# The causal convolution's sample rows computed on GpSimd instead of VectorE

**Profiler page.** How to read it: one execution, slowest core, us unless ns; L and a number is a source line. 1 busy time by engine, 2 the same in 40 slices (tenths; PEclk the granted TensorE clock), 3 DMA queues, 4 the chain that set the end, 5 groups by cost and what they waited for, 6 DMA issues and landing times.

```text
span 2143.9 us, 40449 instructions
## 1 busy us (share of the span) xinstructions
PE 2064.7 (96%) x14517; PEld 1958.8 (91%) x14517; DVE 1247.2 (58%) x2293; ACT 901.2 (42%) x1647; POOL 165.7 (8%) x293
## 2 busy tenths in 40 slices
PE   6989999879998999999999999999999999999997
PEld 5956999769996777999999999999999999999997
DVE  5324988626666899875665545554455554445553
ACT  5423443434444333436444544543344443344443
POOL 6300000021112121001000000000000000000012
PEclk8997999879998999999999999999999999999999
DMA  8352456257776898455655555555555555555573
GB/s 232 93 113 40 122 133 172 66 163 237 239 240 197 267 327 271 133 143 155 191 156 148 146 156 139 155 147 147 157 143 151 153 142 156 149 145 157 144 207 110
DMA packets 545492, 350.54 MB, mean 164 GB/s; under 512 B 15122, under 2 KB 524346, under 8 KB 545007
## 3 DMA queue, kind: packets, MB, share of 16 engines
q1 hardware_dynamic: 518480, 263.55, 45.7%
q0 software_dynamic: 25824, 84.55, 12.4%
q10 hardware_dynamic: 1088, 1.05, 0.1%
HBM read 338.91 MB, written 10.83 MB: 163 GB/s over the span
## 4 chain that ended last, share of the span: by engine, by line
PE 67%; DVE 1%; ACT 0%; issue 0%; POOL 0%; POOLq 0%; DVEq 0%; ACTq 0%
PE psG L1380 21%; PE psG L1381 21%; PE psG L1382 20%; PE psS L1377 2%; PE psM L1380 1%; PE psM L1382 1%; PE psM L1381 1%; PE psM L1374 0%; PE psG L1374 0%; DVE stat L1186 0%; DVE OL L1249 0%; ACT L L752 0%; PE psT L1374 0%; DVE L L1181 0%; DVE L L1182 0%
## 5 line engine op out<-in xcount | busy, mean ns | idle before, releaser
L916 DVE TENSOR_TENSOR WL<-RAW,WH 128x512 fp32r<-128x512 f32 (+1 forms) x996 | 673.2, 691 | 642.9 <-ACT WH L551 641.3
L551 ACT ACTIVATE WH<-RAW 128x512 fp32r<-128x512 f32 (+1 forms) x996 | 615.7, 628 | 850.8 <-PE psG L1382 806.1
L1380 PE MATMUL psG<-XH,WH 128*128 128x320 f32 (+1 forms) x2688 | 854.5, 318 | 8.3 <-ACT iwT L629 5.3
L1381 PE MATMUL psG<-XL,WH 128*128 128x320 f32 (+1 forms) x2688 | 843.3, 314 | 0.0
L1382 PE MATMUL psG<-XH,WL 128*128 128x320 f32 (+1 forms) x2688 | 841.4, 313 | 0.0
L1380 PEld LDWEIGHTS psG<-XH,WH 128*128 128x128 f32 x2688 | 511.5, 190 | 40.1 <-issue 31.3
L1381 PEld LDWEIGHTS psG<-XL,WH 128*128 128x128 f32 x2688 | 511.8, 190 | 1.1
L1382 PEld LDWEIGHTS psG<-XH,WL 128*128 128x128 f32 x2688 | 511.8, 190 | 0.0
L1380 PE MATMUL psG<-MH,WH 128*128 128x320 f32 x960 | 297.9, 310 | 0.3 <-DVE ML L1349 0.3
L1382 PE MATMUL psG<-MH,WL 128*128 128x320 f32 x960 | 296.6, 309 | 0.0
L1381 PE MATMUL psG<-ML,WH 128*128 128x320 f32 x960 | 296.6, 309 | 0.0
(11 more groups left out here) (354 smaller groups left out, 1704.2 us busy)
## 6 DMA issues: line engine op xcount, KB each, us to landing
RAW<-in_w_in SPq DMA_DIRECT2D x160, 512.0 KB, 5.3
RAW<-in_w_ffn_down SPq DMA_DIRECT2D x96, 512.0 KB, 4.8
RAW<-in_w_ffn_gate SPq DMA_DIRECT2D x88, 512.0 KB, 4.9
RAW<-in_w_ffn_up SPq DMA_DIRECT2D x88, 512.0 KB, 4.6
kst<-in_cache_k POOLq DMA_DIRECT2D x64, 512.0 KB, 4.5
vst<-in_cache_v POOLq DMA_DIRECT2D x64, 512.0 KB, 5.9
RAW<-in_w_out SPq DMA_DIRECT2D x32, 512.0 KB, 4.8
RAW<-in_w_attn_br SPq DMA_DIRECT2D x16, 512.0 KB, 4.9
```

The source lines that it names most:

```text
L551: act.activation(WH[:, s % 2, 4 * r:4 * r + 4, c], RAW[:, s, 4 * r:4 * r + 4, c], ACT.Copy).then_inc(hi_done, 1)
L916: dve.tensor_tensor(WL[:, s, k, c], RAW[:, s, k, c], WH[:, s % 2, k, c].bitcast(F32), ALU.subtract).then_inc(lo_done, 1)
L1380: pe.matmul(out, WH[:, s % 2, k], hi, start=start, stop=False)
L1381: pe.matmul(out, WH[:, s % 2, k], lo, start=False, stop=False)
```

**Timings so far.**

- time, median of 3: 2144.13 us (2141.44 to 2153.07)
- profiled execution, its own time: 2145.37 us
- span of its profile: 2143.9 us
- PE busy: 2064.7 us (96%)
- PEld busy: 1958.8 us (91%)
- DVE busy: 1247.2 us (58%)
- ACT busy: 901.2 us (42%)
- POOL busy: 165.7 us (8%)

**Reference program.**

```python
def conv_branch(u, ctx, w_dw, b_dw, ln_g, ln_b, w_b):
    full = jnp.concatenate([ctx.astype(u.dtype), u], axis=1)
    y = lax.conv_general_dilated(full, w_dw[:, None, :], window_strides=(1,), padding='VALID',
                                 dimension_numbers=('NWC', 'WIO', 'NWC'),
                                 feature_group_count=CONV_CH) + b_dw
    y = jax.nn.silu(layernorm(y, ln_g, ln_b))
    return y @ w_b, full[:, -CONV_CTX:]
```

**Change tried.** The sample rows leave VectorE. GpSimd makes them after its last value page: for each channel tile four quarters of 16 rows, each a product over 31 taps (128x496) and a tree of five additions (128x240, 128, 64, 32, 16), which leave 16 rows in yg; then it adds the bias, waits until VectorE has finished the tile's prompt rows, copies the 64 rows into ub and adds them to the running sums. Every one of its 215 steps waits for the one before by a semaphore. VectorE keeps the taps of the prompt rows, their last addition and their running sums, spread over the same weight splits in 33 steps for a tile where it had 35. The running sums have a buffer of their own, and TensorE waits for GpSimd too before it multiplies them by ones, with one matmul over 320 columns in place of two over 256 and 64. The diff, without the order in which buffers are placed:

```diff
--- before.py
+++ after.py
@@ -172,7 +172,7 @@
     ("vs", [NS, CC], F32, ST_V, ST_GA),
     ("Ss", [NS, LS], F32, ST_INDEX, ST_SOFTMAX), ("Ws", [NS, LS], F32, ST_INDEX, ST_SOFTMAX),
     ("m8s", [NS, 8], F32, ST_INDEX, ST_CZ),
-    ("L", [P, B // 2, LW], F32, ST_CZ, ST_GA), ("ya", [P, 2, SEQ], F32, ST_GA, ST_WA), ("yp", [P, NS // 2, CW], F32, ST_GA, ST_WA),
+    ("L", [P, B // 2, LW], F32, ST_CZ, ST_GA), ("ya", [P, 2, SEQ], F32, ST_GA, ST_WA), ("yp", [P, NS // 4, CW], F32, ST_GA, ST_WA), ("ysum", [P, NQ], F32, ST_GA, ST_NORM), ("yg", [P, NS], F32, ST_GA, ST_WA),
     ("pairM", [NS, LW], F32R, ST_SOFTMAX, ST_SOFTMAX), ("sel", [NS, B // 2, ROWS], F32R, ST_SOFTMAX, ST_SOFTMAX),
     ("PTn", [NS, B // 2, ROWS], F32, ST_SOFTMAX, ST_GA),
     ("osb", [P, 2, 4 * P], F32, ST_GA, ST_WA),
...
@@ -275,9 +275,10 @@
     uss = T["uss"]
     utok, ustok, ya, yp_, csq, crt, SGB, sq2, rf, gt, ut, at2, ytok = (
         T[x] for x in ("utok", "ustok", "ya", "yp", "csq", "crt", "SGB", "sq2", "rf", "gt", "ut", "at", "ytok"))
-    CONV = CW + 4
+    CONV = CW + 2
     sqa = T["sqa"]
-    ysum, csa = [ub[:, 0, NQ:NQ + SEQ], ub[:, 1, NQ:NQ + NS]], csq[:, 0, :]
+    POOLED = CT * 27 - 1
+    ysum, yg, csa = T["ysum"], T["yg"], csq[:, 0, :]
 
     nothing = zer[:, 0:4 * IH].rearrange("p (k n) -> p k n", k=4)
 
@@ -502,11 +503,32 @@
                 v_pages(g)
 
 
+            steps = 0
+
+            def step(ins):
+                nonlocal steps
+                ins.then_inc(va_sm, 1)
+                steps += 1
+                pool.wait_ge(va_sm, steps)
+
+            for c in range(CT):
+                for n in range(4):
+                    past = bass.AP(tensor=ub, offset=c * UW + UP + n * (B // 4) * (CTX + Q), ap=[[CT * UW, P], [CTX + Q, B // 4], [1, Q], [1, CW]])
+                    step(pool.tensor_tensor(yp_[:].rearrange("p (b q) w -> p b q w", q=Q), past,
+                                            wdw[:, c, None, None, :].to_broadcast([P, B // 4, Q, CW]), ALU.mult))
+                    for half, rest in ((16, 15), (8, 8), (4, 4), (2, 2)):
+                        step(pool.tensor_tensor(yp_[:, :, 0:rest], yp_[:, :, 0:rest], yp_[:, :, half:half + rest], ALU.add))
+                    step(pool.tensor_tensor(yg[:, NS // 4 * n:NS // 4 * n + NS // 4], yp_[:, :, 0], yp_[:, :, 1], ALU.add))
+                step(pool.tensor_scalar(yg[:], yg[:], prm[:, R_BDW + c:R_BDW + c + 1], None, ALU.add))
+                pool.wait_ge(yc_done, c + 1)
+                step(pool.tensor_copy(ub[:, c, SEQ:NQ], yg[:]))
+                if c:
+                    step(pool.tensor_tensor(ysum[:, SEQ:NQ], yg[:], ysum[:, SEQ:NQ] if c > 1 else ub[:, 0, SEQ:NQ], ALU.add))
+            assert steps == POOLED
+
             for c in range(1, CT):
                 pool.wait_ge(cs_sq, c + 1)
-                if c > 1:
-                    pool.wait_ge(va_sm, c - 1)
-                pool.tensor_tensor(csa, csq[:, c, :], csa, ALU.add).then_inc(va_sm, 1)
+                step(pool.tensor_tensor(csa, csq[:, c, :], csa, ALU.add))
 
             pool.wait_ge(cl_dn, CT)
             for i, (a, b) in enumerate([(0, 4), (4, KT)]):
@@ -1204,30 +1226,20 @@
                 if w < CW:
                     z, x, tap = ya[:, w % 2, :], ub[:, c, w:w + SEQ], wdw[:, c, w:w + 1]
                     if w == 0:
-                        dve.wait_ge(yc_done, 2 * c)
+                        dve.wait_ge(yc_done, c)
                         ch.step(dve.tensor_scalar(z, x, tap, bias, ALU.mult, ALU.add))
                     elif w == 1:
                         ch.step(dve.tensor_scalar(z, x, tap, None, ALU.mult))
                     else:
                         ch.wait_back(1)
                         ch.step(dve.scalar_tensor_tensor(z, x, tap, z, ALU.mult, ALU.add))
-                else:
-                    half = slice(SEQ, SEQ + NS // 2) if w == CW + 1 else slice(SEQ + NS // 2, NQ)
+                elif w == CW:
                     ch.wait()
-                    if CW < w < CW + 3:
-                        ch.step(dve.tensor_reduce(ub[:, c, half], yp_[:], AX, ALU.add))
-                        ch.wait()
-                    if w < CW + 2:
-                        past = bass.AP(tensor=ub, offset=c * UW + UP + (w - CW) * (B // 2) * (CTX + Q), ap=[[CT * UW, P], [CTX + Q, B // 2], [1, Q], [1, CW]])
-                        ch.step(dve.tensor_tensor(yp_[:].rearrange("p (b q) w -> p b q w", q=Q), past,
-                                                  wdw[:, c, None, None, :].to_broadcast([P, B // 2, Q, CW]), ALU.mult))
-                    elif w == CW + 2:
-                        dve.tensor_scalar(ub[:, c, SEQ:NQ], ub[:, c, SEQ:NQ], bias, None, ALU.add).then_inc(yc_done, 1)
-                        dve.tensor_tensor(ub[:, c, 0:SEQ], ya[:, 0, :], ya[:, 1, :], ALU.add).then_inc(yc_done, 1)
-                    elif c:
-                        dve.wait_ge(yc_done, 2 * c + 2)
-                        for to, part in zip(ysum, (slice(0, SEQ), slice(SEQ, NQ))):
-                            ch.step(dve.tensor_tensor(to, ub[:, c, part], to if c > 1 else ub[:, 0, part], ALU.add))
+                    dve.tensor_tensor(ub[:, c, 0:SEQ], ya[:, 0, :], ya[:, 1, :], ALU.add).then_inc(yc_done, 1)
+                elif c:
+                    dve.wait_ge(yc_done, c + 1)
+                    ch.wait()
+                    ch.step(dve.tensor_tensor(ysum[:, 0:SEQ], ub[:, c, 0:SEQ], ysum[:, 0:SEQ] if c > 1 else ub[:, 0, 0:SEQ], ALU.add))
 
             def convs(lo_, hi_):
                 for i in range(lo_, hi_):
@@ -1798,10 +1810,10 @@
                 x_out(G0["gbB"] + u // 4, u % 4)
                 if u == 1:
                     pe.wait_ge(ys_dn, 1)
-                    mm(MB[0][:, 0:SEQ], ones[:], ysum[0])
-                    mm(MB[0][:, SEQ:NQ], ones[:], ysum[1]).then_inc(tot_mm, 1)
+                    pe.wait_ge(va_sm, POOLED)
+                    mm(MB[0][:, 0:NQ], ones[:], ysum[:]).then_inc(tot_mm, 1)
                 if u == 4:
-                    pe.wait_ge(va_sm, CT - 1)
+                    pe.wait_ge(va_sm, POOLED + CT - 1)
                     mm(MB[1][:, 0:NQ], ones[:], csa).then_inc(tot_mm, 1)
             pe.wait_ge(mu_dn, CT)
             pe.wait_ge(cs_rt, 1)
```

More of the change, by code:

```diff
@@ L222 @@
 PLACING = ("Ss Ws SGA ub oT vs m8s cmp gsb QK qsz IW Sp Wp esel qm cms ikTa hT ML SGB L ikst oh iqT vtok iqs v2 iktok relb "
-           "bT7 bNw relx vst CH CL Tb ikb osb wrow yp ya PTn ikT iwT rf cblk m8p xtok xs xTs kst OH csq rl sct kTs ktok "
-           "ytok pairM Lp utok ustok pT sq rt vT sq2 gt at rp sel uss sgt crt sqa ut prow rln iwtok e8 ").split()
+           "bT7 bNw relx vst CH CL Tb ikb osb wrow yp ysum yg ya PTn ikT iwT rf cblk m8p xtok xs xTs kst OH csq rl sct kTs "
+           "ktok ytok pairM Lp utok ustok pT sq rt vT sq2 gt at rp sel uss sgt crt sqa ut prow rln iwtok e8 ").split()
 def layer(nc, I, O):
```

**Predicted.** The prediction took TensorE to bound the kernel where the change acts; -2 (VectorE relief) + 12 (wait for GpSimd) + 4 (lateness and clock) gave 14 us more, 2158 us, with a range of 2143 to 2188 us.

**Effect.** New time over old: 1.0169, so slower.

| | before | after |
|---|---|---|
| time, median of 4 | 2143.34 us (2141.44 to 2153.07) | 2180.89 us (2177.23 to 2185.75) |
| ratio after to before | | 1.0169 (1.0136 to 1.0203) |
| span of the profile | 2143.9 us | 2182.1 us |
| PE busy | 2064.7 us | 2067.3 us |
| DVE busy | 1247.2 us | 1247.8 us |

A forecast was written before the change was run, and what follows sets the result against it.

The forecast's parts named there:

- What bounds, and where the cost sits: Where the change acts, TensorE bounds, busy all 33 us from 837 to 870 us; VectorE has 31.0 filled.
- relief of VectorE: VectorE loses 38 us of products and reductions but only has to keep ahead of TensorE: at most 2 us gained.
- the new wait for the channel sums: In the gate stage TensorE waits for GpSimd, which has 119 us free; TensorE stands for about 12 us.
- The length of GpSimd's chain: After its last value page GpSimd needs 125 us for 32 quarters plus 6 us, 131 us in all, ending near 968 us.
- The 12 us of the stop: TensorE, wanting the channel sums at 956.1 us, stands about 12 us until GpSimd ends near 968 us.
- 3.9 us for a quarter: One product and five additions on GpSimd, taken at 3.9 us because VectorE is busy most of the time.
- the disturbance: VectorE's effect on GpSimd: an addition takes 0.88 us at best, 1.14 as median; a quarter 3.2 undisturbed, 4.0 disturbed.
- The undisturbed price: GpSimd's steps without disturbance: 0.1 us fixed in each and 2.4 ns an element, so 3.2 us a quarter.
- bias, copy and sum: GpSimd's steps besides the quarters: 6 us for biases, copies and sums over the whole chain.
- The lateness of TensorE: Slowed VectorE makes TensorE arrive later, mostly overlapping the wait; 4 us added for this and the clock together.
- The clock: TensorE's clock may fall in the stop; counted within the 4 us that also covers TensorE arriving later.
- -2 + 12 + 4: Whole-kernel sum: 2 us gained on VectorE, 12 us TensorE standing, 4 us later arrival and clock; 14 us slower.

**Why the forecast was right in direction and too small.**

**The measured outcome.** 37.6 us slower (2143.34 to 2180.89) where 14 were forecast, for this reason: GpSimd's chain of 215 dependent steps took 157 us where 119 were free, and TensorE, which needs its sums in the middle of its own work, stood 31.5 us. Undisturbed the chain would take an estimated 126 us, eight times what its last tile took in the stop. Of the other 31 us at least 25 come from VectorE beside it, whose weight splits (the low parts of the weights, RAW less WH) and taps read two inputs from SBUF. With 29 of 31 taps left out and the splits turned to pure writes the chain took 132 us, the stop was 13.4 us and the time 1.0059 of before, not 1.0169; with the taps alone left out it was still 154 us and 1.0163. So the splits alone are enough for most of it; what the taps alone would do is open. With GpSimd's same steps and nobody waiting for them the time was 1.0055 of before.

**What bounds, and where the cost sits: right.** The forecast said that TensorE bounds this stretch, that relief of VectorE gains little, and that the new wait for the channel sums decides. The relief was put at 2 us and is 0 as far as can be measured: with the sample rows left out of both engines the ratio was 1.0003 (0.9981 to 1.0024). TensorE's one wait for VectorE near the change, for OL (the low part of the attention output), stayed 2.5 us there, and grew to 6.5 us with the chain.

**The length of GpSimd's chain: this step failed.** The 12 us of the stop were 131 us of chain less 119 free. The chain was put at 131 us, 16.4 for each channel tile, from 3.9 us for a quarter (one product and five additions over 16 rows), and took 157. The last tile, in the stop, took 15.7 us; the first six, beside VectorE, 20.8 each. Six times 4.4 are the 26 us that were missing. The forecast took the disturbance from one kind of addition over 320 elements (0.88 us and 1.14 us) and spread it over elements, 2.4 against 3.3 ns. It is a surcharge for each step: 16 elements took 0.22 us in the stop and 0.45 beside VectorE, 496 elements 1.21 and 1.39, so 0.12 to 0.22 us in every one of the six steps of a quarter, about 1.1 us where the forecast had 0.7 to 0.8. The undisturbed price was short as well, 3.62 us a quarter where it had 3.2: 16 elements already take 0.22 us, with 0.08 us to the next step, so the fixed part is about 0.27 us and not 0.1 and a little. Beside VectorE a quarter so took 4.8 us and not 3.9, and bias, copy and sum about 1.7 us a tile and not 0.75. The range, up to 2188 us, holds the measured time by luck: even at 4.0 us a quarter, the most that the forecast named, the chain is 134 us and the sum 17.

**The lateness of TensorE: right in kind, wrong in how it adds.** The forecast put 4 us on top for VectorE slowed and for the clock. TensorE did come 7.1 us late, which the stop swallowed, since the end of the chain set the time. The clock was an extra: 2.6 us behind the stop, with the granted clock at 0.50 in its first 5 us. So the sum -2 + 12 + 4 became 0 + 38.8 + 2.6 from the last value page on, 38.8 being the end of the chain at 157.8 less the 119.0 when the sums were wanted before.

**Half as many steps, each twice as long, did not save it.** With two halves in place of four quarters GpSimd had its additions done 32 us sooner and TensorE never waited for it, but VectorE's taps went from 0.48 to 1.03 us and its splits from 0.69 to 1.09 us, TensorE waited 29 us for VectorE, and the ratio was 1.0180. Between these two sizes the loss stayed and only who paid for it changed; other sizes were not tried.

**What two engines share.** When GpSimd's steps were memsets, VectorE's splits and taps had their old durations (0.69 and 0.48 us), and TensorE its 119.0 us. An addition of 0.42 us on VectorE that began 0.24 us into a product of GpSimd ended 2.3 us later, just behind the product. The Trainium skill, "SBUF — State Buffer", section "Who interferes with whom", says that a VectorE instruction with two SBUF inputs contends with a GpSimd instruction that reads SBUF, and not with one that only writes. By that rule the memsets had to be harmless to splits and taps, and the splits harmful to a chain that reads. The traces agree with both: splits at 0.69 us beside memsets and 0.93 beside the chain, and a chain of 154 us beside splits that read and 132 beside splits that only write.

**What to carry to other kernels.**

Work moved to a second engine is worth the wait it removes, here none, and is charged at the price it has beside the first engine, by the step: a fixed part and a part by elements, here 0.27 us and 2.0 ns an element as read from the stop, and under load a surcharge for every step, here 0.12 to 0.22 us. A short step of the same kind, under load, shows the fixed part and the surcharge. Where GpSimd reads SBUF next to VectorE instructions with two SBUF inputs, look for the loss twice, once in GpSimd's chain and once in VectorE's own pace, and look at what waits for each. Before a join is placed in the stream of the bounding engine, compare the free time up to it with the whole chain, and leave room: a stop there costs its length and some clock behind it.

**What the hardware showed beside that.**

- The splits alone are enough to slow the chain. With taps and splits on VectorE it took 157 us, with the splits but 29 of 31 taps gone 154 us, with the splits writing only as well 132 us. Less work on VectorE did not help in proportion; no run has the taps without the splits.
- The disturbance stays in kind when GpSimd's steps double in size, but falls on VectorE: its mean tap was 0.75 us beside quarters and 1.03 us beside halves.
- VectorE instructions that read one input from PSUM and one from SBUF were not touched by it: the gating products (SGA) took 0.48 us before, after, and beside halves.
- The two instructions that open a tile, each with one tensor input (TENSOR_SCALAR over 256 elements, 0.41 and 0.35 us before), were: 0.80 and 0.57 us beside the chain. Beside memsets one pair of the two took 0.68 and 0.72 us and the other its old time, so for them writes alone may not be harmless; no run settles it.
- After 31 us in which TensorE did nothing the granted clock was 0.50 (1.2 GHz) for 5 us and 0.84 in the next 5, then 1.00 (2.4 GHz); before the change it was 1.00 from the last value page to the matmul of the squares.

```profile
991.00:996.00 5.00, 4.23 (x14) 3.87 (x15) 0.00 (x0) 0.00 (x0) 0.54 (x2) 0.50 0.00 0
996.00:1001.00 5.00, 5.00 (x31) 5.00 (x30) 2.99 (x6) 1.75 (x3) 0.00 (x0) 0.84 0.00 0
```
